# Combining the partial spectra of a Fourier-mixing kernel on VectorE, with half the matmuls in its second step

## Chip, cores and metric

The kernel runs on all 8 cores of one Trainium2 chip. Each core takes 4 of the 32 batch entries and needs nothing from the others. The metric is the device time in microseconds (us) of the slowest core. A kernel's time is the median of its runs.

## What is computed

One layer of a hybrid encoder on an input of 32 x 2048 tokens x 1024 features, cut here to what matters:

```python
h = rms_norm(x, pre_g)
p = einsum('bsd,de->bse', h, w_in)                # 2560 columns
u_a, v_a, g_a, z_b, g_b = split(p)                # 512 columns each
a = spatial_gating(gelu(u_a), gelu(v_a), w_s, b_s, ln_g, ln_b) * silu(g_a)
zg = z_b.reshape(bsz, s, 4, 128)                  # 4 groups of 128 channels
f = fft.fftn(zg, axes=(1, 3), norm="ortho").real  # 2048 positions and 128 channels
b = (einsum('bsgc,gce->bsge', f, w_f) + b_f) * silu(g_b)
y = einsum('bse,ed->bsd', concatenate([a, b], -1), w_out)
x = x + rms_norm(y, post_g)
```

The change lies in the lines of `f` and `b`: a two-dimensional Fourier transform per group, of which only the real part is kept, followed by a linear map per group.

## The kernel before

Every engine has one list of instructions, and `Sched.emit` appends to it. An engine works through its list in the order of the calls in the program, so this order of calls is the order of the work. A wait is a list of events (a semaphore and a count) given to `emit`; the engine stands at that instruction until all of them have come, and everything behind it in that list stands too.

Per batch entry a core goes through these stages:

1. Four blocks of 512 tokens (`s2_tasks`). TensorE projects the normalised and transposed tokens to z, v, u, g_b and g_a, 8 matmuls of 512 columns per tile, and ScalarE and VectorE take the results from PSUM. The gating ends each block (lines 447 to 461); its products go to `guT`, and `silu(g_b)` lies in `sgbT`.
2. The Fourier stage (`dft_tasks`, lines 477 to 557), described below.
3. The output projection (`wout_tasks`, from line 561), 16 tiles of 128 tokens with 16 matmuls each, followed by the normalisation, the residual and the store. Its first tile needs `sgbT` of all four groups.

The Fourier stage splits the 2048 positions into 4 interleaved sequences r = 0 to 3. For a group g, `a_task(g, r)` multiplies the z of that group and that sequence with cosine and sine matrices (`DA`): 4 matmuls of 257 columns for the cosine and 4 for the sine, into two PSUM banks. Only 257 of 512 frequencies are held, the rest follow by symmetry. For r = 0 and 1 ScalarE copies the two results to slots of `vnG` (lines 496 and 498). For r = 2 and 3 VectorE adds them to and subtracts them from the copies of r - 2 (lines 509 and 511), four instructions per task, of which each subtraction waits for the addition ahead of it. Eight bf16 slots per group hold these partial spectra; two groups alternate between two sets (`gbuf = g % 2`).

`b_task(g, m)` makes 512 of the 2048 output positions of a group, m = 0 to 3. It sums four products of slots and the group's matrices `WB` (cosine and sine, plain and negated) into columns 0 to 256 of a PSUM bank and four more, with the slot read backwards, into columns 257 to 511: 8 matmuls per task, 32 per group. `BSPEC` and `BSPEC_UP` (lines 518 to 526) list the pairs of matrix and slot. VectorE then adds the bias and multiplies with `sgbT` in place (line 542). The PSUM banks come from a ring of six (`pm_ring`); an A task takes two, a B task one.

All matmuls are emitted by `mm_group` (lines 351 to 359), which puts the waits of a group on its first matmul. In the profile they are therefore all on line 357 and are told apart by their tiles: `p_pM<-s_DA,s_z_sb` is an A task, `p_pM<-s_vnG,s_WB` a B task. The order of the tasks is written out by hand, and within each entry the four r or the four m follow one another:

```python
order = [("A", 0), ("A", 1), ("B", 0), ("A", 2), ("B", 1), ("A", 3), ("B", 2), ("B", 3)]
```

Two tiles `gv` of 128 x 512 float32 (`gv_ring`) serve the v tasks and the output projection and are idle in the Fourier stage. The residual's loads of x in stage 3 (line 568) go to the memory of `vnG` and wait for the last B matmul.

Of the kernel before, what the change touches and what calls it, by code (L numbers as in the profile page):

```python
# [9 lines left out]
BF16 = mybir.dt.bfloat16  # L10
AF = mybir.ActivationFunctionType
ALU = mybir.AluOpType
# [7 lines left out]
NJ = 257  # L20
# [69 lines left out]
def build_program(NB, debug=False):  # L90
# [21 lines left out]
    S = Sched()  # L112
    es = ExitStack()
    with es:
        def sb(name, shape, dt):
            return es.enter_context(nc.sbuf_tensor("s_" + name, list(shape), dt))

        def ps(name, shape, dt):
            return es.enter_context(nc.psum_tensor("p_" + name, list(shape), dt))
# [4 lines left out]
        WB = sb("WB", [128, 4, 4, 128], BF16)  # L124
# [8 lines left out]
        vnG = sb("vnG", [128, 16, 512], BF16)  # L133
# [4 lines left out]
        gv = [sb(f"gv{i}", [128, 512], F32) for i in range(2)]  # L138
        sga = [sb(f"sga{i}", [128, 512], BF16) for i in range(2)]
        pT = [ps(f"pT{i}", [128, 8, 128], BF16) for i in range(2)]  # L140
        pM = [ps(f"pM{i}", [128, 512], F32) for i in range(6)]
# [21 lines left out]
        gv_ring = Ring(2)  # L163
# [69 lines left out]
        for k in range(8):  # L233
# [6 lines left out]
                       waits=[e_ld], sem=True)  # L240
        p0, w0 = pm_ring.acquire()
        e_mmR = S.emit("pe", lambda h, p0=p0: h.matmul(pM[p0][:], lhsT=ones, rhs=guf[:, 0:512], start=True, stop=True),
                       waits=[e_ld, e_csc, w0], sem=True)
        e_cst = None
        for hh in range(4):
            e_cst = S.emit("dve", lambda h, hh=hh, p0=p0: h.scalar_tensor_tensor(
                out=cst[:, hh, :], in0=pM[p0][:, hh * 128:(hh + 1) * 128], scalar=lnb[:, hh:hh + 1], in1=cst[:, hh, :],
# [3 lines left out]
        for ci, cm in enumerate((cc, scm)):  # L251
            p1, w1 = pm_ring.acquire()
            e_mm = None
            for g in range(4):
                e_mm = S.emit("pe", lambda h, g=g, p1=p1, cm=cm: h.matmul(
                    pM[p1][:, g * 128:(g + 1) * 128], lhsT=cm, rhs=gv[1][:, g * 128:(g + 1) * 128], start=True, stop=True),
                    waits=[e_csc, e_wf, w1], sem=True if g == 3 else None)
            pv = pM[p1][:].rearrange("p (a b) -> p a b", a=4)
            e1 = S.emit("act", lambda h, pv=pv, ci=ci: h.activation(out=WB[:, :, 2 * ci, :], in_=pv, func=AF.Copy),
                        waits=[e_mm], sem=True)  # L260
            e2 = S.emit("act", lambda h, pv=pv, ci=ci: h.activation(out=WB[:, :, 2 * ci + 1, :], in_=pv, func=AF.Copy, scale=-1.0),
                        waits=[e_mm], sem=True)
# [5 lines left out]
        e_B_c = e_wb + [e_cols[3]]  # L268
# [82 lines left out]
        def mm_group(pbank_ap_list, specs, waits):  # L351
            e = None
            n = len(specs)
            for j, spec in enumerate(specs):
                oap, lhsT, rhs, st, sp_ = spec[:5]
                xw = [spec[5]] if len(spec) > 5 else []
                e = S.emit("pe", lambda h, oap=oap, lhsT=lhsT, rhs=rhs, st=st, sp_=sp_: h.matmul(oap, lhsT=lhsT, rhs=rhs, start=st, stop=sp_),  # L357
                           waits=(list(waits) + xw) if j == 0 else xw, sem=True if j == n - 1 else None)
            return e
# [117 lines left out]
        def dft_tasks(b):  # L477
            tasks = []
            g_ev = {}

            def a_task(g, r):
                gbuf = g % 2
                G = lambda j: vnG[:, gbuf * 8 + j, 0:NJ]
                p0_, w0_ = pm_ring.acquire()
                p1_, w1_ = pm_ring.acquire()
                specs = []
                for t in range(4):
                    lhsT = z_sb[:, t * 4 + r, g * 128:(g + 1) * 128]
                    specs.append((pM[p0_][:, 0:NJ], lhsT, DA[:, r, t, 0, 0:NJ], t == 0, t == 3))
                    specs.append((pM[p1_][:, 0:NJ], lhsT, DA[:, r, t, 1, 0:NJ], t == 0, t == 3))  # L490
                zw = [z_ready[(b, t, r)] for t in range(4)]
                gw = [vn_ready[("G", b, blk)] for blk in range(4)]
                e_mm = mm_group(None, specs, zw + [w0_, w1_, late["da"]])
                wprev = [g_ev.get(("B", g - 2))]
                if r < 2:
                    e0 = S.emit("act", lambda h: h.activation(out=G(2 * r), in_=pM[p0_][:, 0:NJ], func=AF.Copy),
                                waits=[e_mm] + gw + wprev, sem=True)
                    e1 = S.emit("act", lambda h: h.activation(out=G(2 * r + 1), in_=pM[p1_][:, 0:NJ], func=AF.Copy),
                                waits=[e_mm] + gw + wprev, sem=True)
                    pm_ring.release(p0_, [e0])  # L500
                    pm_ring.release(p1_, [e1])
                    g_ev[("A", g, r)] = [e0, e1]
                else:
                    src = g_ev[("A", g, r - 2)]
                    evs = []
                    for cs, pb in ((0, p0_), (1, p1_)):
                        old = 2 * (r - 2) + cs
                        new_ = 4 + 2 * (r - 2) + cs
                        e_s = S.emit("dve", lambda h, pb=pb, old=old, new_=new_: h.tensor_tensor(
                            out=G(new_), in0=pM[pb][:, 0:NJ], in1=G(old), op=ALU.add), waits=[e_mm] + src + gw + wprev, sem=True)  # L510
                        e_d = S.emit("dve", lambda h, pb=pb, old=old: h.tensor_tensor(
                            out=G(old), in0=pM[pb][:, 0:NJ], in1=G(old), op=ALU.subtract), waits=[e_s], sem=True)
                        pm_ring.release(pb, [e_d])
                        evs += [e_s, e_d]
                    g_ev[("A", g, r)] = evs
                z_ready[("A", b)] = e_mm

            BSPEC = {0: ((0, 4), (0, 6), (3, 5), (3, 7)),
# [3 lines left out]

            BSPEC_UP = {0: ((1, 0), (1, 3), (3, 1), (2, 2)),
# [3 lines left out]

            def b_task(g, m):
                gbuf = g % 2
                p, w = pm_ring.acquire()  # L530
                specs = []
                for n, (idx, slot) in enumerate(BSPEC[m]):
                    specs.append((pM[p][:, 0:NJ], WB[:, g, idx, :], vnG[:, gbuf * 8 + slot, 0:NJ], n == 0, n == 3))
                for n, (idx, slot) in enumerate(BSPEC_UP[m]):
                    specs.append((pM[p][:, NJ:512], WB[:, g, idx, :], vnG[:, gbuf * 8 + slot, 255:0:-1], n == 0, n == 3))
                aw = []
                for r in range(4):
                    aw += g_ev[("A", g, r)]
                e_mm = mm_group(None, specs, aw + [w, e_B_c])
                ks = slice(m * 512, (m + 1) * 512)  # L540
                sw = [sgb_ready[(b, m, g)]]
                e_o = S.emit("dve", lambda h: h.scalar_tensor_tensor(out=sgbT[:, g, ks], in0=pM[p][:], scalar=bfc[:, g:g + 1],
                                                                    in1=sgbT[:, g, ks], op0=ALU.add, op1=ALU.mult),
                             waits=[e_mm] + sw + [e_B_c], sem=True)
                pm_ring.release(p, [e_o])
                g_ev[("B", g)] = e_mm
                vn_ready[("B", b)] = e_mm
                sgb_ready[(b, "b", g, m)] = e_o

            order = [("A", 0), ("A", 1), ("B", 0), ("A", 2), ("B", 1), ("A", 3), ("B", 2), ("B", 3)]  # L550
            for kind, g in order:
                for j in range(4):
                    if kind == "A":
                        tasks.append(lambda g=g, j=j: a_task(g, j))
                    else:
                        tasks.append(lambda g=g, j=j: b_task(g, j))
            return tasks
# [91 lines left out]
        for b in range(NB):  # L649
# [47 lines left out]
            for t in dft_tasks(b):  # L697
                t()
# [3 lines left out]
        if debug:  # L702
# [7 lines left out]
            evs = []  # L710
# [88 lines left out]
```

How the kernel before makes its waits and increments, by code:

```python
    def replay(self, eng, h):  # L52
        seen = {}
        for fn, ws, inc in self.ops[eng]:
            need = {}
            for (s, v) in ws:
                if seen.get(s, 0) >= v:
                    continue
                need[s] = max(need.get(s, 0), v)
            items = list(need.items())
            for (s, v) in items[:-1]:
                h.wait_ge(self.semh[s], v)
                seen[s] = v
            ins = fn(h)
            if items:
                s, v = items[-1]
                ins._wait_ge(self.semh[s], v)
                seen[s] = v
            if inc is not None:
                ins.then_inc(self.semh[inc[0]], inc[1])
```

## Time and profile before

| | |
|---|---|
| median of 3 runs | 1055.53 us |
| runs | 1054.89 to 1057.53 us |
| profiled execution, span of its slowest core (core 7) | 1053.1 us |
| spans of the 8 cores in it | 1044.9 to 1053.1 us |
| TensorE busy / VectorE busy / ScalarE busy / GpSimd busy | 91% / 47% / 44% / 26% |

The profiled execution's span runs from the first to the last instruction of a core. No device time is recorded for that execution alone; the runs' median stands 2.4 us above its span. In the profile PE is TensorE's matmuls, DVE is VectorE, ACT is ScalarE and POOL is GpSimd. PEclk is the clock that was granted to TensorE as a share of 2.4 GHz. The busy time of a run of pipelined matmuls is the union of their spans; one matmul's listed duration is longer than its distance to the next.

### The profile page before, as it was taken

How to read it: one execution, taken by the hardware profiler on the slowest of the kernel's cores; microseconds unless marked ns; L12 is line 12 of the kernel's file. 1: busy time of each engine (PE TensorE's matmuls, PEld its weight loads, DVE VectorE, ACT ScalarE, POOL GpSimd, SP SyncE). 2: the span in 40 equal slices, each digit the busy share in tenths (PEclk: the TensorE clock that was granted, in tenths of full speed). 3: DMA queues.
4: the chain of work that ended last, by engine and by line, in shares of the span. 5: the costliest groups of instructions: out<-in, count | busy, mean ns of one | idle time of the engine just before them, and what ended most of it. 6: DMA issues, size and time to landing. Idle time of an engine off the chain costs nothing.

```text
span 1053.1 us, 14066 instructions; the slowest of 8 cores (1044.9 to 1053.1 us)
## 1 busy us (share of the span) xinstructions
PE 958.1 (91%) x5394; PEld 510.6 (48%) x5394; DVE 495.9 (47%) x813; ACT 465.1 (44%) x877; POOL 272.2 (26%) x584
## 2 busy tenths in 40 slices
PE   2359969989999999999999999998999999998994
PEld 1124434448444544447544444457544445447642
DVE  2342322438575334337675325227676334227674
ACT  3233546641335556461235656552234655541231
POOL 1011212320343232220243222230243323210143
PEclk8669989999999999999999999999999999999998
DMA  6950344210685212110586121210387120000386
GB/s 198 266 176 19 101 144 136 81 40 1 221 294 177 68 40 64 58 41 1 170 285 225 60 62 42 63 56 2 141 296 244 40 80 21 1 1 1 106 302 232
DMA packets 36211, 119.92 MB, mean 114 GB/s; under 512 B 4656, under 2 KB 4784, under 8 KB 36016
## 3 DMA queue, kind: packets, MB, share of 16 engines
q1 hardware_dynamic: 26928, 85.46, 26.5%
q0 software_dynamic: 9216, 33.56, 8.0%
q8 instruction: 42, 0.69, 0.3%
q14 instruction: 25, 0.20, 0.1%
HBM read 85.45 MB, written 33.55 MB: 113 GB/s over the span
## 4 chain that ended last, share of the span: by engine, by line
PE 83%; DMA 7%; DVE 4%; ACT 3%; issue 1%; SPq 1%; POOL 1%; DVEq 0%; ACTq 0%
PE p_pM L357 81%; DMA s_guT<-w_in 3%; PE p_pT L335 2%; DMA s_xbuf<-w_out 2%; DMA s_sgbT<-w_in 1%; ACT s_hT L346 1%; DVE p_pM L455 1%; DVE s_guT L457 1%; SPq L171 1%; ACT s_sga L429 1%; DMA s_vnG<-x 1%; DVE s_xb L320 1%; ACT s_xb L313 0%; DMA s_xbuf<-x 0%; DMA out<-s_vnG 0%
## 5 line engine op out<-in xcount | busy, mean ns | idle before, releaser
L357 PE MATMUL p_pM<-s_hT,s_wi 128*128 128x512 bf16 x1536 | 341.0, 379 | 0.0
L357 PE MATMUL p_pM<-s_wi,s_hT 128*128 128x512 bf16 x1024 | 234.4, 388 | 15.1 <-ACT s_hT L346 15.1
L357 PEld LDWEIGHTS p_pM<-s_hT,s_wi 128*128 128x128 bf16 x1536 | 148.5, 98 | 171.0
L357 PEld LDWEIGHTS p_pM<-s_wi,s_hT 128*128 128x128 bf16 x1024 | 107.7, 107 | 129.9 <-ACT s_hT L346 17.5
L592 ACT ACTIVATE s_gv<-p_pM 128x512 f32<-128x512 f32 x128 | 75.2, 593 | 178.6 <-PE p_pM L357 178.6
L455 DVE SCALAR_TENSOR_TENSOR p_pM<-p_pM,s_cols,s_cst 128x512 f32<-128x512 f32 x64 | 48.2, 753 | 193.8 <-PE p_pM L357 193.8
L357 PE MATMUL p_pM<-s_wo,s_guT 128*128 128x512 bf16 x512 | 121.0, 379 | 0.0
L357 PE MATMUL p_pM<-s_wo,s_sgbT 128*128 128x512 bf16 x512 | 120.9, 379 | 0.0
L596 DVE TENSOR_TENSOR s_z_sb<-p_pM,s_postg 128x512 f32<-128x512 f32 x128 | 82.4, 686 | 76.2 <-ACT s_gv L592 76.2
L431 POOL TENSOR_TENSOR s_guT<-s_guT,s_sga 128x512 bf16<-128x512 bf16 x64 | 73.6, 1152 | 162.5 <-ACT s_sga L429 162.5
L320 DVE TENSOR_SCALAR s_xb<-s_xbuf,s_stt 128x1024 bf16<-128x1024 f32 x64 | 48.0, 753 | 102.0 <-POOL s_stt L318 95.8
L612 DVE SCALAR_TENSOR_TENSOR s_vnG<-s_z_sb,s_stt,s_vnG 128x1024 f32<-128x1024 f32 x64 | 81.5, 1275 | 5.6 <-DMA s_vnG<-x 5.5
L357 PE MATMUL p_pM<-s_DA,s_z_sb 128*128 128x257 bf16 x512 | 68.6, 294 | 13.7 <-DVE s_guT L457 13.4
L357 PEld LDWEIGHTS p_pM<-s_wo,s_sgbT 128*128 128x128 bf16 x512 | 50.1, 98 | 60.4
L335 PE MATMUL p_pT<-s_ident,s_xb 128*128 128x128 bf16 x512 | 41.2, 227 | 41.5 <-DVE s_xb L320 34.8
L357 PEld LDWEIGHTS p_pM<-s_wo,s_guT 128*128 128x128 bf16 x512 | 50.1, 98 | 59.6
L379 ACT ACTIVATE s_z_sb<-p_pM 128x512 bf16<-128x512 f32 x64 | 38.2, 597 | 82.1 <-PE p_pM L357 79.8
L313 ACT ACTIVATE s_xb<-s_xbuf 128x1024 bf16<-128x1024 f32 x64 | 67.3, 1053 | 6.7 <-PE p_pT L335 5.8
L429 ACT ACTIVATE s_sga<-p_pM 128x512 bf16<-128x512 f32 x64 | 38.1, 598 | 64.1 <-PE p_pM L357 62.9
L346 ACT ACTIVATE s_hT<-p_pT 128x1024 bf16<-128x1024 bf16 x64 | 65.0, 1019 | 1.6 <-PE p_pT L335 1.6
L403 DVE TENSOR_SCALAR s_vnG<-s_gv,s_stt 128x512 bf16<-128x512 f32 x64 | 35.0, 546 | 65.0 <-POOL s_stt L401 65.0
L357 PEld LDWEIGHTS p_pM<-s_DA,s_z_sb 128*128 128x128 bf16 x512 | 51.9, 105 | 28.1 <-DVE s_guT L457 15.7
(50 smaller groups left out, 830.5 us busy)
## 6 DMA issues: line engine op xcount, KB each, us to landing
s_xbuf<-x SPq DMA_DIRECT2D x64, 512.0 KB, 3.9
s_vnG<-x SPq DMA_DIRECT2D x64, 512.0 KB, 5.4
out<-s_vnG POOLq DMA_DIRECT2D x64, 512.0 KB, 5.3
s_sgbT<-w_in SPq DMA_DIRECT2D x24, 256.0 KB, 5.7
s_guT<-w_in SPq DMA_DIRECT2D x16, 256.0 KB, 5.3
s_xbuf<-w_out SPq DMA_DIRECT2D x8, 512.0 KB, 4.4
s_DA<-da SPq DMA_DIRECT2D x1, 2064.0 KB, 14.7
s_postg<-postg_bc SPq DMA_DIRECT2D x1, 512.0 KB, 15.5
```

Of the source, the lines that this page charges most:

```text
L313: e_sq = S.emit("act", lambda h: h.activation(out=xb[q][:], in_=xbuf[s][:], func=AF.Square, accum_out=stt[:, c_ss:c_ss + 1]), waits=[e_ld, ...
L320: e_cv = S.emit("dve", lambda h: h.tensor_scalar(out=xb[q][:], in0=xbuf[s][:], scalar1=stt[:, c_r:c_r + 1], scalar2=32.0, op0=ALU.mult, op ...
L335: e_tr = S.emit("pe", lambda h, k=k: h.transpose(out=pT[t][:, k, :], in_=xb[q][:, k * 128:(k + 1) * 128], identity=ident[:]), waits=[e_cv, ...
L346: e_ev = S.emit("act", lambda h: h.activation(out=hT[hs][:, :, ii * 128:(ii + 1) * 128], in_=pT[t][:, :, :], func=AF.Copy), waits=[e_tr, h ...
L357: e = S.emit("pe", lambda h, oap=oap, lhsT=lhsT, rhs=rhs, st=st, sp_=sp_: h.matmul(oap, lhsT=lhsT, rhs=rhs, start=st, stop=sp_), waits=(li ...
L379: e_ev = S.emit("act", lambda h: h.activation(out=z_sb[:, blk * 4 + r, :], in_=pM[p][:], func=AF.Copy), waits=[e_mm, z_ready.get(("A", b - ...
L429: e_s = S.emit("act", lambda h: h.activation(out=sga[a_][:], in_=pM[p][:], func=AF.Silu), waits=[e_mm, aw], sem=True)
L431: e_m = S.emit("pool", lambda h: h.tensor_tensor(out=guT[:, e, tok], in0=guT[:, e, tok], in1=sga[a_][:], op=ALU.mult), waits=[e_s, gu_read ...
L455: e_1 = S.emit("dve", lambda h: h.scalar_tensor_tensor(out=pv, in0=pv, scalar=lng[:, hh:hh + 1], in1=cb, op0=ALU.mult, op1=ALU.add), waits ...
L592: e_sq = S.emit("act", lambda h, dh=dh, j_=j_: h.activation(out=gv[j_][:], in_=pM[pp[dh]][:], func=AF.Square, accum_out=stt[:, c_ss + dh:c ...
L596: e_a = S.emit("dve", lambda h, dh=dh, cs_=cs_: h.tensor_tensor(out=ot[:, cs_], in0=pM[pp[dh]][:], in1=postg[:, cs_], op=ALU.mult), waits= ...
L612: e_fin = S.emit("dve", lambda h: h.scalar_tensor_tensor(out=xr, in0=ot, scalar=stt[:, c_r:c_r + 1], in1=xr, op0=ALU.mult, op1=ALU.add), w ...
```

## The change

After the four A tasks of a group, a new `c_task` on VectorE adds and subtracts four pairs of slots: (4, 6), (5, 7), (3, 0) and (1, 2). This gives eight combined spectra, s0 to s3 and d0 to d3. A difference is written to a free buffer, first the idle `gv` tile read as bf16, afterwards the slot that the pair ahead no longer needs; the sum goes in place. Each of the eight instructions waits for the one ahead of it. `c_task(g)` is called from `b_task(g, 0)`. A B task then sums two products for the lower and two for the upper columns, 4 matmuls in place of 8. Its first matmul waits for all eight combinations in place of the A tasks' events. No DMA is added, removed or moved, and ScalarE's and GpSimd's lists stay the same.

```diff
+            def c_task(g):
+                gbuf = g % 2
+                free = gv[gbuf][:].bitcast(BF16)[:, 0:NJ]
+                zin = []
+                for r in range(4):
+                    zin += g_ev[("A", g, r)]
+                zin = zin + ([g_ev[("B", g - 2)]] if g >= 2 else [])
+                gwait = gv_ring.free[gbuf]
+                out = {}
+                evs = []
+                for key, ia, ib in (("0", 4, 6), ("1", 5, 7), ("2", 3, 0), ("3", 1, 2)):
+                    va = vnG[:, gbuf * 8 + ia, 0:NJ]
+                    vb = vnG[:, gbuf * 8 + ib, 0:NJ]
+                    e_d = S.emit("dve", lambda h, va=va, vb=vb, free=free: h.tensor_tensor(out=free, in0=va, in1=vb, op=ALU.subtract),
+                                 waits=zin + list(gwait) + evs[-1:], sem=True)
+                    e_s = S.emit("dve", lambda h, va=va, vb=vb: h.tensor_tensor(out=va, in0=va, in1=vb, op=ALU.add),
+                                 waits=[e_d], sem=True)
...
+                    free = vb
+                    evs += [e_d, e_s]
+                comb[g] = (out, evs)
+
+            BSPEC = {0: ((CW, "s0"), (SWN, "s1")), 1: ((CW, "d2"), (SW, "s3")),
+                     2: ((CW, "d0"), (SWN, "d1")), 3: ((CWN, "s2"), (SW, "d3"))}
...
             def b_task(g, m):
                 gbuf = g % 2
                 p, w = pm_ring.acquire()
+                if m == 0:
+                    c_task(g)
+                cm, cev = comb[g]
                 specs = []
                 for n, (idx, slot) in enumerate(BSPEC[m]):
-                    specs.append((pM[p][:, 0:NJ], WB[:, g, idx, :], vnG[:, gbuf * 8 + slot, 0:NJ], n == 0, n == 3))
+                    specs.append((pM[p][:, 0:NJ], WB[:, g, idx, :], cm[slot], n == 0, n == 1))
                 for n, (idx, slot) in enumerate(BSPEC_UP[m]):
-                    specs.append((pM[p][:, NJ:512], WB[:, g, idx, :], vnG[:, gbuf * 8 + slot, 255:0:-1], n == 0, n == 3))
-                aw = []
-                for r in range(4):
-                    aw += g_ev[("A", g, r)]
-                e_mm = mm_group(None, specs, aw + [w, e_B_c])
+                    specs.append((pM[p][:, NJ:512], WB[:, g, idx, :], cm[slot][:, 255:0:-1], n == 0, n == 1))
+                e_mm = mm_group(None, specs, cev + [w, e_B_c])
+                if m == 3:
+                    gv_ring.release(gbuf, [e_mm])
```

## Rows read from the trace of the kernel before

**Rows 1.** The page's head, its busy times and the chain that ended last.

```profile
span 1053.1 us, 14066 instructions; the slowest of 8 cores (1044.9 to 1053.1 us)
...
PE 958.1 (91%) x5394; PEld 510.6 (48%) x5394; DVE 495.9 (47%) x813; ACT 465.1 (44%) x877; POOL 272.2 (26%) x584
...
PE 83%; DMA 7%; DVE 4%; ACT 3%; issue 1%; SPq 1%; POOL 1%; DVEq 0%; ACTq 0%
```

**Rows 2.** Timeline of PE, second entry: start us, us, instructions, idle before and releaser.

```profile
469.63 1.07 PE L357 MATMUL p_pM<-s_DA,s_z_sb 128*128 128x257 bf16 x8
472.22 1.07 PE L357 MATMUL p_pM<-s_DA,s_z_sb 128*128 128x257 bf16 x8 [1.52 <-DVE s_guT L457]
475.14 5.05 PE L357 MATMUL p_pM<-s_DA,s_z_sb 128*128 128x257 bf16 x32 [1.86 <-DVE s_guT L457]
...
482.29 3.67 PE L357 MATMUL p_pM<-s_vnG,s_WB 128*128 128x257 bf16 x32
485.79 3.80 PE L357 MATMUL p_pM<-s_DA,s_z_sb 128*128 128x257 bf16 x32
489.43 3.67 PE L357 MATMUL p_pM<-s_vnG,s_WB 128*128 128x257 bf16 x32
...
496.58 7.17 PE L357 MATMUL p_pM<-s_vnG,s_WB 128*128 128x257 bf16 x64
503.59 1.89 PE L357 MATMUL p_pM<-s_wo,s_guT 128*128 128x512 bf16 x8
```

**Rows 3.** Timeline of DVE in the same stage.

```profile
477.15 0.43 DVE L509 TENSOR_TENSOR s_vnG<-p_pM,s_vnG 128x257 bf16<-128x257 f32 x1 [2.06 <-PE p_pM L357]
...
480.00 0.43 DVE L511 TENSOR_TENSOR s_vnG<-p_pM,s_vnG 128x257 bf16<-128x257 f32 x1
481.66 0.43 DVE L509 TENSOR_TENSOR s_vnG<-p_pM,s_vnG 128x257 bf16<-128x257 f32 x1 [1.23 <-PE p_pM L357]
482.13 0.43 DVE L511 TENSOR_TENSOR s_vnG<-p_pM,s_vnG 128x257 bf16<-128x257 f32 x1
482.47 0.42 DVE L509 TENSOR_TENSOR s_vnG<-p_pM,s_vnG 128x257 bf16<-128x257 f32 x1
...
484.51 0.43 DVE L511 TENSOR_TENSOR s_vnG<-p_pM,s_vnG 128x257 bf16<-128x257 f32 x1
484.86 2.71 DVE L542 SCALAR_TENSOR_TENSOR s_sgbT<-p_pM,s_cols,s_sgbT 128x512 bf16<-128x512 f32 x4
```

**Rows 4.** Groups of instructions by line and shape: busy us, mean ns of one, idle before.

```profile
L612 DVE SCALAR_TENSOR_TENSOR s_vnG<-s_z_sb,s_stt,s_vnG 128x1024 f32<-128x1024 f32 x64 | 81.5, 1275 | 5.6 <-DMA s_vnG<-x 5.5
...
L320 DVE TENSOR_SCALAR s_xb<-s_xbuf,s_stt 128x1024 bf16<-128x1024 f32 x64 | 48.0, 753 | 102.0 <-POOL s_stt L318 95.8 <-ACT s_hT L346 5.0 <-ACT s_xb L313 0.9
L457 DVE TENSOR_TENSOR s_guT<-p_pM,s_guT 128x512 bf16<-128x512 f32 x64 | 44.3, 692 | 6.5
...
L542 DVE SCALAR_TENSOR_TENSOR s_sgbT<-p_pM,s_cols,s_sgbT 128x512 bf16<-128x512 f32 x64 | 43.3, 741 | 0.0
...
L509 DVE TENSOR_TENSOR s_vnG<-p_pM,s_vnG 128x257 bf16<-128x257 f32 x64 | 27.0, 422 | 23.5 <-PE p_pM L357 23.4
...
L214 DVE TENSOR_SCALAR s_wi<-s_sgbT,s_cols 128x512 bf16<-128x512 f32 x24 | 11.7, 486 | 15.2 <-DMA s_sgbT<-w_in 14.8
```

**Rows 5.** Windows of the second entry: stretch, length, busy by engine, then PEclk, DMA share.

```profile
473.00:474.00 1.00, 0.29 (x3) 0.00 (x1) 1.00 (x2) 0.67 (x2) 0.00 (x0) 1.00 0.06 16
...
476.00:477.00 1.00, 1.00 (x6) 0.73 (x5) 0.00 (x0) 0.00 (x0) 0.00 (x0) 0.50 0.00 0
...
478.00:479.00 1.00, 1.00 (x11) 0.87 (x10) 0.97 (x4) 0.00 (x0) 0.00 (x0) 1.00 0.00 0
```

**Rows 6.** Timeline of PE, the same place in the first, third and fourth entries.

```profile
233.21 8.28 PE L357 MATMUL p_pM<-s_DA,s_z_sb 128*128 128x257 bf16 x48 [1.86 <-DVE s_guT L457]
...
716.39 7.17 PE L357 MATMUL p_pM<-s_DA,s_z_sb 128*128 128x257 bf16 x48 [1.86 <-DVE s_guT L457]
...
955.43 7.17 PE L357 MATMUL p_pM<-s_DA,s_z_sb 128*128 128x257 bf16 x48 [1.86 <-DVE s_guT L457]
```

More of the change, by code:

```diff
@@ L516, in a_task @@
                 z_ready[("A", b)] = e_mm
-            BSPEC = {0: ((0, 4), (0, 6), (3, 5), (3, 7)),
[3 rows of a table removed]
-            BSPEC_UP = {0: ((1, 0), (1, 3), (3, 1), (2, 2)),
[3 rows of a table removed]
+            CW, CWN, SW, SWN = 0, 1, 2, 3
+            comb = {}
+            def c_task(g):
[15 more added lines that the diff above has]
+                                 waits=[e_d], sem=True)
+                    out["s" + key] = va
+                    out["d" + key] = free
+                    free = vb
[3 more added lines that the diff above has]
+                     2: ((CW, "d0"), (SWN, "d1")), 3: ((CWN, "s2"), (SW, "d3"))}
+            BSPEC_UP = {0: ((CWN, "s2"), (SWN, "d3")), 1: ((CW, "d0"), (SW, "d1")),
+                        2: ((CW, "d2"), (SWN, "s3")), 3: ((CW, "s0"), (SW, "s1"))}
             def b_task(g, m):
```

6 rows, old and new, of tables (BSPEC, BSPEC_UP) are left out of this document.

## The prediction

> **What bounds the kernel now.** I read the page's busy times and its chain of waits first. TensorE is busy for 91% of the span and carries 83% of the chain that ended last [rows 1]. VectorE is busy for 47%, and that share is what makes the change look cheap. It is an average over stages, so I next read the timelines of both engines in the Fourier stage of the second batch entry.
>
> On TensorE [rows 2] the reader is to see that, from the first B task to the output projection, nothing separates the groups: B0 starts at 482.29, A2 at 485.79, B1 at 489.43, and the projection at 503.59. These 21.30 us per entry are matmuls without a gap. A B matmul costs 3.50/32 = 0.109 us, an A matmul 3.64/32 = 0.114 us. So the 128 B matmuls of an entry take 14.0 us, and A2 and A3 together 7.3 us.
>
> On VectorE [rows 3] the reader is to see how late it is. TensorE is through with A1 at 482.29, while VectorE still subtracts for A1 until 484.51 + 0.43 = 484.94, 2.65 us later. Today nobody waits for this, because B0 needs only A0's spectra, and those were done at 480.00 + 0.43 = 480.43.
>
> **The change part by part.**
>
> *Removed.* 64 B matmuls per entry at 0.109 us are 7.0 us, and over four entries 28.0 us. All of it lies on TensorE's path.
>
> *Added: the combine's own duration.* No row shows a VectorE instruction with two bf16 inputs from SBUF, so I bound it. The add and subtract with an input in PSUM take 0.422 us for 257 columns and 0.692 us for 512 (L509 and L457, [rows 4]), which is 1.06 ns per column and a fixed 0.15 us. The upper end is the same 0.43 us as there. For a lower slope, L320 and L214, which read SBUF, differ by 0.267 us for 512 columns, 0.52 ns each. With the fixed 0.15 us this gives 0.15 + 257 x 0.52 ns = 0.285 us. I take 0.285 us, because the new operands are all in SBUF and of 16 bits, and L320, at half of L457's time per column, is the nearest row that reads SBUF and writes 16 bits. L612 speaks for the upper end: it has two float32 inputs in SBUF and takes 1.275 us for 1024 columns, over 1 ns each. No gain is possible here: VectorE executes eight instructions that it did not have.
>
> *Added: their chain.* Each of the eight waits for the one ahead. A subtraction of L511 that waits for its addition starts 482.13 - 481.66 = 0.47 us after it, 0.04 more than the duration; an addition that waits for nothing starts 0.34 us after the instruction ahead [rows 3]. So a combine takes C = 8 x (0.285 + 0.04) = 2.6 us, with 8 x 0.47 = 3.8 at the upper end and 8 x (0.285 - 0.09) = 1.6 at the lower. The Trainium skill's page "VectorE: DVE Perf Modes", section "The DRAIN you can't avoid", holds that a semaphore between VectorE instructions costs nothing extra. The rows 0.47 against 0.34 do not agree with that; by that rule the sum below would be about 17 us smaller.
>
> *Moved: what B waits for.* This is the large term. `c_task(g)` is called from B's first task, so its eight instructions stand in VectorE's list behind the evictions of the A tasks that were called last, those of A(g+1), although they need only group g. B0 therefore waits from 482.29 until 484.94 + 0.04 + 2.6, and 0.05 us for TensorE's start: a stall of 5.35 us where there was none. Behind B0's first matmul TensorE's list holds A2; it could run, but stands. The four bias instructions of B0 follow the combine on VectorE and need B0 anyway. At 2.71 us for four (L542, [rows 3]) they end before A2's evictions begin. B1 behind A2 and B2 behind A3 thus meet the same 5.35 us. B3 follows B2 directly. Its combine stands behind B2's four bias instructions: the first starts 0.6 us after B2, they end at 3.3, the combine at 5.9, and B3 can start at 6.0 where TensorE is done with B2 at 1.75. That is a stall of 4.25 us. The projection needs the first bias result of B3, which is there before B3's last matmul ends, so no further wait.
>
> *Sum at full clock.* Per entry 3 x 5.35 + 4.25 + 4 x 1.75 (B) + 7.28 (A2, A3) = 34.6 us in place of 21.3: +13.3, over four entries +53.
>
> *The clock.* Two stalls of 1.52 and 1.86 us with 8 matmuls between them [rows 2] are followed by a granted clock of 0.50, the level of 1.2 GHz, while matmuls already run again; later it is back at 1.00, 2.4 GHz [rows 5]. What that costs is in the rows of the same place: 48 matmuls at full clock take 3.80 + 16 x 0.114 = 5.62 us; they took 8.28, 7.17 and 7.17 us [rows 6], and in the second entry the 32 took 5.05 in place of 3.80 [rows 2]. The costs are 2.66, 1.55, 1.55 and 1.25, mean 1.75 us. The new stalls are three times as long, so I take it that each brings the clock down and costs this mean once, between zero and 2.66. After B2's stall there are only 16 matmuls; at half clock they end 1.75 us later, the last bias instruction and with it B3 about 1.1 us later. Per entry 3 x 1.75 + 1.1 = 6.35, over four entries +25.
>
> *At nothing.* `gv` is idle in this stage, and its next user, the projection, comes after the last B matmul anyway. The loads of x wait for the last B matmul as before; SP's and GpSimd's lists do not change. If those loads were on the edge, L612 would show it: it waits 5.6 us in all of the kernel [rows 4].
>
> The sum is made against the profiled execution's span of 1053.1 us, 2.4 us under the median of 1055.53. Since every term is a difference, I add it to the median: 1055.5 + 53 + 25 = 1134 us.
>
> **The rivals.**
>
> *One column per cycle.* If the combine runs like L509 and L612, C is 3.8 and 16 combines add 16 x 1.16 = 19 us: 1153 us. L612 speaks for it, L320 against it. The Trainium skill's page "VectorE: DVE Perf Modes", section "The perf-mode tier table (the rule you actually need)", has the two-input instruction at twice the rate on bf16 in SBUF; no run here shows it yet. Chance 0.13.
>
> *The clock stays up.* Stalls as in the sum, but no loss of clock: 1109 us. Against it stands [rows 5], where far shorter stalls preceded a fall. Chance 0.12.
>
> *The chain costs nothing extra.* If each instruction follows like L509 behind L511, which waits for nothing, the pace is 0.195 us, C is 1.6, and 16 x 1.04 = 17 us go: 1117 us. The 0.47 us of the pair that waits speaks against it [rows 3]. It is what the Trainium skill's rule on semaphores, named above, would make of the chain. Chance 0.04.
>
> *The combine is taken early.* A combine needs only its own group's evictions. If VectorE took it in its idle 1.23 us ahead of A1's evictions [rows 3], the tail of 2.65 us would vanish from the wait. VectorE's own work would then bound the stage: from 477.15 four groups of evictions at 3.28, four combines at 2.6, three groups of bias instructions at 2.71 and one more at 0.74 end at 509.5, 6 us after 503.59: 1055.5 + 24 = 1079 us. The order of the calls speaks against it. Chance 0.04.
>
> *Faster.* The same mechanism with enough cover: TensorE's stalls per entry stay below the 7.0 us that the matmuls save. With none the time is 1055.5 - 28.0 = 1027 us. For it speaks only VectorE's 47%. Against it: even a combine that takes no time would leave three tails of 2.7 and one of 1.6 us, 9.8 us per entry. Chance 0.03.
>
> **How the numbers follow.** The forecast has the remaining 0.64. Its own range is 1118 to 1150, from a clock loss per stall of 0.7 to 2.66 us. Over 8 in 10 I reach down to the case without clock loss, with some room, and up past the one of one column per cycle: 1104 to 1160 us. A measurement of this kernel tells about 0.3%, 3 us, from no change. All cases but the last are slower: 0.97. Of the last I give 0.02 to faster and 0.01 to a stall that just eats the saving.
>
> **What the profile after would show.** The B matmuls' group has 256 instructions in place of 512. On TensorE each B stretch has 16 matmuls in 1.75 us at full clock, with idle time of 5.4 us ahead of B0, B1, B2 and of about 4 ahead of B3, released by VectorE's new lines. Those lines show eight instructions at 0.285 us, 0.325 apart. The granted clock reads 0.50 behind these stalls. VectorE's busy time grows by 128 x 0.285 = 36 us. The stage from B0 to the projection takes 34 to 43 us. The prediction is wrong if the first combine starts ahead of A1's evictions, if the stalls stay under 4 us, or if the clock stays at 1.00 behind them.

## The result, and the profile after

The changed kernel takes 1141.7 us (median; 1140.96 to 1145.71) against 1056.53 us for the kernel before: a ratio of 1.0803, 95% interval 1.0777 to 1.0830, or 85 us more. Each experiment below is held against further runs of the kernel before: 1056.03 us for the first four experiments, 1055.82 for the last three. In some executions the cores of one die showed a lower granted clock and the time was 4 to 16% longer; the medians given are without them. The forecast was 1134 us in a range of 1104 to 1160. Spans of the eight cores lie between 1130.8 and 1139.8 us; the rows below are of the slowest, core 5.

The page's head, busy times and chain of the changed kernel answer to [rows 1]:

```profile
span 1139.8 us, 13690 instructions; the slowest of 8 cores (1130.8 to 1139.8 us)
...
PE 969.8 (85%) x5138; PEld 504.2 (44%) x5138; DVE 538.3 (47%) x941; ACT 465.2 (41%) x877; POOL 274.8 (24%) x584
...
PE 77%; DVE 10%; DMA 6%; ACT 3%; issue 2%; SPq 1%; POOL 1%; DVEq 0%; ACTq 0%
```

TensorE has 256 instructions fewer and is yet busy for 12 us longer, since matmuls at half clock follow each other at half the pace (0.21 us apart behind the stalls, 0.109 before). VectorE's share is 47% as before, but its part of the chain rose from 4% to 10%. Whoever looks only at the busy shares sees no reason for 85 us.

TensorE's timeline of the second entry, to be held against [rows 2]:

```profile
493.59 8.20 PE L357 MATMUL p_pM<-s_DA,s_z_sb 128*128 128x257 bf16 x48 [1.86 <-DVE s_guT L457]
506.96 1.44 PE L357 MATMUL p_pM<-s_vnG,s_WB 128*128 128x257 bf16 x6 [5.17 <-DVE s_vnG L536]
...
510.34 4.94 PE L357 MATMUL p_pM<-s_DA,s_z_sb 128*128 128x257 bf16 x32
520.79 1.44 PE L357 MATMUL p_pM<-s_vnG,s_WB 128*128 128x257 bf16 x6 [5.52 <-DVE s_vnG L536]
...
524.17 4.85 PE L357 MATMUL p_pM<-s_DA,s_z_sb 128*128 128x257 bf16 x32
534.19 1.44 PE L357 MATMUL p_pM<-s_vnG,s_WB 128*128 128x257 bf16 x6 [5.17 <-DVE s_vnG L536]
...
541.15 1.47 PE L357 MATMUL p_pM<-s_vnG,s_WB 128*128 128x257 bf16 x6 [3.38 <-DVE s_vnG L536]
...
544.55 3.08 PE L357 MATMUL p_pM<-s_wo,s_guT 128*128 128x512 bf16 x8
```

The reader is to see four idle times in brackets where there was none, all released by line 536, the last instruction of a combine. TensorE was through with A1 at 501.63 (506.96 less the wait of 5.17 and the 0.16 us by which the last matmul outlasts its slot), so the stage takes 544.55 - 501.63 = 42.9 us in place of 21.3. In the four entries it takes 42.2 to 42.9 us, together 84 us more than before, and that is the difference. It also shows that the 16 B matmuls of B0 take 510.34 - 506.96 = 3.38 us, 0.21 each, and not 0.109.

VectorE's timeline ahead of B0, to be held against [rows 3]:

```profile
501.00 0.43 DVE L509 TENSOR_TENSOR s_vnG<-p_pM,s_vnG 128x257 bf16<-128x257 f32 x1 [2.00 <-PE p_pM L357]
...
503.86 0.43 DVE L511 TENSOR_TENSOR s_vnG<-p_pM,s_vnG 128x257 bf16<-128x257 f32 x1
504.20 0.29 DVE L534 TENSOR_TENSOR s_gv<-s_vnG 128x257 bf16<-128x257 bf16 x1
504.52 0.30 DVE L536 TENSOR_TENSOR s_vnG<-s_vnG 128x257 bf16<-128x257 bf16 x1
...
506.51 0.30 DVE L536 TENSOR_TENSOR s_vnG<-s_vnG 128x257 bf16<-128x257 bf16 x1
```

The eight instructions stand behind A1's evictions, 0.33 us apart, and end at 506.81; TensorE starts at 506.96. Windows around the end of this stall (the number behind the busy times is PEclk):

```profile
505.00:506.00 1.00, 0.00 (x0) 0.00 (x0) 0.90 (x4) 0.00 (x0) 0.00 (x0) 1.00 0.00 0
506.00:507.00 1.00, 0.04 (x1) 0.07 (x2) 0.74 (x3) 0.00 (x0) 0.00 (x0) 0.50 0.00 0
...
511.00:512.00 1.00, 1.00 (x6) 0.73 (x5) 0.33 (x1) 0.00 (x0) 0.00 (x0) 0.50 0.00 0
...
513.00:514.00 1.00, 1.00 (x12) 0.87 (x10) 0.00 (x0) 0.48 (x2) 0.00 (x0) 1.00 0.00 0
```

The clock falls to 0.50 (1.2 GHz) in the last microsecond of the stall, when most of the waiting is over, and stays there for over 5 us of matmuls: 6 or 7 start per us, 12 once it is back.

### The profile page after: what moved, and what is told of

Same layout as the page of the kernel before. It is cut to its first block, busy times and chain, and to the rows that moved or that the text cites. A ratio compares the mean times of both kernels' runs of the same rounds, so it can differ in the third digit from the quotient of the medians.

```text
span 1139.8 us, 13690 instructions; the slowest of 8 cores (1130.8 to 1139.8 us)
## 1 busy us (share of the span) xinstructions
PE 969.8 (85%) x5138; PEld 504.2 (44%) x5138; DVE 538.3 (47%) x941; ACT 465.2 (41%) x877; POOL 274.8 (24%) x584
## 4 chain that ended last, share of the span: by engine, by line
PE 77%; DVE 10%; DMA 6%; ACT 3%; issue 2%; SPq 1%; POOL 1%; DVEq 0%; ACTq 0%
PE p_pM L357 75%; DMA s_guT<-w_in 3%; PE p_pT L335 2%; DVE s_vnG L536 2%; DVE s_vnG L509 2%; DVE s_vnG L511 1%; DVE s_vnG L534 1%; DMA s_sgbT<-w_in 1%; DMA s_xbuf<-w_out 1%; ACT s_hT L346 1%; DVE p_pM L455 1%; DVE s_guT L457 1%; SPq L171 1%; ACT s_sga L429 1%; DMA out<-s_vnG 1%
## 5 line engine op out<-in xcount | busy, mean ns | idle before, releaser
L357 PE MATMUL p_pM<-s_wo,s_guT 128*128 128x512 bf16 x512 | 123.3, 384 | 0.0
L357 PE MATMUL p_pM<-s_vnG,s_WB 128*128 128x255 bf16 (+1 forms) x224 | 55.7, 409 | 76.4 <-DVE s_vnG L536 76.4
L357 PE MATMUL p_pM<-s_DA,s_z_sb 128*128 128x257 bf16 x512 | 79.2, 325 | 13.4 <-DVE s_guT L457 13.4
L622 POOL TENSOR_TENSOR s_stt<-s_stt 128x1 f32<-128x1 f32 x64 | 11.9, 186 | 286.7 <-ACT s_gv L615 286.6
L357 PEld LDWEIGHTS p_pM<-s_DA,s_z_sb 128*128 128x128 bf16 x512 | 58.9, 117 | 32.7 <-DVE s_guT L457 15.7
L357 PEld LDWEIGHTS p_pM<-s_vnG,s_WB 128*128 128x128 bf16 x224 | 30.6, 142 | 93.0 <-issue 65.6
```

## The experiments

**The combine earlier in VectorE's list.**

```diff
                 z_ready[("A", b)] = e_mm
+                if r == 3:
+                    c_task(g)
...
-                if m == 0:
-                    c_task(g)
```

> The combine of a group is called right after the group's last A task, so on VectorE it stands ahead of the evictions of A(g+1); nothing else differs from the changed kernel. Theory of the order (most of the stall is the tail of A(g+1)'s evictions ahead of the combine, and the combine itself): the stall ahead of B0 falls from 5.2 us to about 0.9, but VectorE then needs 3.28 (evictions) + 2.65 (combine) + 2.71 (bias) = 8.65 us per group where TensorE needs 5.4, so from B0 to the projection an entry takes about 30 us (42.9 in the changed kernel, 21.3 before): 1056.5 + 4 x 9 = 1092 us, up to 1115 if the clock still falls. Rival, that VectorE's total work bounds the stage whatever the order: no difference from the changed kernel, about 1140 us. Rival, that a hidden combine brings the saving: 1028 us.

Measured: 1094.44 us, ratio to the kernel before 1.0356 (1.0332 to 1.0379). So 47 of the 85 us hang on the place of the combine alone. The waits of TensorE in this kernel (total us, times, longest):

```profile
PE p_pM L357 <- DVE s_sgbT L565: 25.1, 11, 2.9
PE p_pM L357 <- DVE s_vnG L538: 15.6, 7, 3.5
```

The wait for the combine fell from 76.4 us (16 waits) in the changed kernel to 15.6. In its place TensorE waits 25.1 us for the bias instructions (line 565), which come behind evictions and combine and free the PSUM banks of the next A tasks. That VectorE's work bounds the stage is right too, but only after the order is mended; as the sole cause it would have shown no difference. A hidden combine does not bring the 28 us.

**Matmuls in the stalls.**

```diff
+                if m == 0:
+                    mm_group(None, [(pM[p][:], WB[:, g, 0, :], wi[:, 0, 0:512], True, True)]
+                             * (18 if g == 3 else 22), [w, e_B_c])
                 specs = []
```

> Ahead of each group's B tasks TensorE runs 22 matmuls of 512 columns (18 ahead of B3) whose result is overwritten; they need nothing of the combine and fill the stall, so the clock has no reason to fall. Work is only added. If the clock costs what the trace of the changed kernel shows (B and A stretches behind the stalls at 1.2 GHz, about 9 us per entry): 1141.7 - 37 = 1105 us, granted clock 1.00 from B0 to the projection but for the fall that is there before A1, and waits of TensorE for the combine under 1 us each. If the clock is a by-product and the time is set by VectorE alone: 1142 us. If the added 84 x 4 matmuls are paid: 1142 + 4 x 18 = 1214 us.

Measured: 1106.87 us, ratio 1.0483 (1.0459 to 1.0507). Adding 84 matmuls of 512 columns per entry makes the changed kernel 35 us faster. Its TensorE timeline and windows:

```profile
492.64 4.91 PE L357 MATMUL p_pM<-s_wi,s_WB 128*128 128x512 bf16 x22
497.87 0.83 PE L357 MATMUL p_pM<-s_vnG,s_WB 128*128 128x257 bf16 x6 [0.33 <-DVE s_vnG L536]
...
499.64 3.74 PE L357 MATMUL p_pM<-s_DA,s_z_sb 128*128 128x257 bf16 x32
...
527.10 1.89 PE L357 MATMUL p_pM<-s_wo,s_guT 128*128 128x512 bf16 x8
```

```profile
493.00:497.00 4.00, 4.00 (x21) 1.81 (x19) 3.73 (x12) 0.00 (x0) 0.00 (x0) 1.00 0.00 0
498.00:503.00 5.00, 5.00 (x47) 4.40 (x46) 2.78 (x5) 1.33 (x4) 0.00 (x0) 1.00 0.01 3
```

B0 starts 5.23 us after TensorE could, as late as in the changed kernel, but at a clock of 1.00: its 16 matmuls take 1.77 us. The stage from 492.64 to 527.10 takes 34.5 us, where the sum at full clock in the prediction has 34.6. The edit adds work and moves nothing else, so the clock is worth 34.8 us (1141.7 - 1106.87), 8.7 per entry.

**The chain of waits.**

```diff
-                    e_d = S.emit("dve", ..., out=free, in0=va, in1=vb, op=ALU.subtract),
-                                 waits=zin + list(gwait) + evs[-1:], sem=True)
+                dst = [gb[:, 0:NJ], gb[:, 258:258 + NJ], gb[:, 516:516 + NJ], sga[gbuf][:, 0:NJ]]
...
+                    evs.append(S.emit("dve", ..., out=dst[n], in0=va, in1=vb, op=ALU.subtract), waits=zin + gwait)
...
+                    evs.append(S.emit("dve", ..., out=va, in0=va, in1=vb, op=ALU.add), waits=[evs[n]])
```

> The four differences of a group go to four buffers of their own (three in the idle gv tile, one in the idle sga tile), the four sums follow in place; each sum waits for a difference four instructions back, so no instruction waits for the one ahead of it. Same place in the order, same number of instructions. Theory that a wait for the instruction ahead costs 0.13 us on VectorE (0.46 against 0.34 us in the evictions): start to start falls from 0.33 to about 0.21 us, a combine from 2.65 to 1.7 us, 16 of them give 15 us: 1126 us. Theory that a semaphore between VectorE instructions costs nothing: 0.33 us as before and 1142 us.

Measured: 1118.98 us, ratio 1.0596 (1.0576 to 1.0616), 23 us under the changed kernel. VectorE's timeline:

```profile
496.38 0.69 DVE L538 TENSOR_TENSOR s_gv<-s_vnG 128x257 bf16<-128x257 bf16 x3
496.99 0.29 DVE L538 TENSOR_TENSOR s_sga<-s_vnG 128x257 bf16<-128x257 bf16 x1
497.19 0.90 DVE L544 TENSOR_TENSOR s_vnG<-s_vnG 128x257 bf16<-128x257 bf16 x4
```

The same eight instructions, each still 0.29 us long, take 498.09 - 496.38 = 1.71 us in place of 2.61: 0.20 apart where nothing has to wait for its neighbour, 0.33 where it has. The edit also gives the differences other destinations, but the four sums go in place as before and are 0.20 apart too. Sixteen combines give 14 us by that. The other 8 us are matmuls that ran at half clock for a shorter time: in this entry the stage is 5.5 us shorter, 3.6 of them by the four combines, and the rest lies in the matmuls behind the stalls (0.3 us behind B0's, 1.3 behind B1's, 0.3 behind B3's); the 32 matmuls of A3 take 3.74 us, at full clock, where they took 4.85. The Trainium skill ("VectorE: DVE Perf Modes", "The DRAIN you can't avoid") found no extra cost of a semaphore behind each of eight tensor copies; for this chain of additions and subtractions the rows do not agree, with 0.33 against 0.20 us.

**The halved second step alone.**

```diff
-                    e_d = S.emit("dve", ...)
-                    e_s = S.emit("dve", ...)
-                    out["s" + key] = va
-                    out["d" + key] = free
+                    out["s" + key] = vnG[:, gbuf * 8 + ia, 0:NJ]
+                    out["d" + key] = vnG[:, gbuf * 8 + ib, 0:NJ]
```

> Only the halved second step: 4 matmuls per B task, no combine on VectorE; the B tasks multiply the uncombined slots, so the combination is left out of the computation, and B waits for the A tasks as before the change. Theory of the saving as predicted (matmuls at 0.109 us lie on TensorE's path): 1056.5 - 28 = 1028 us. Theory that VectorE bounds the stage once B is short (evictions 3.28 + bias 2.71 = 6.0 us per group against 5.4 of TensorE; three groups of bias and two of evictions, the tail and the first bias of B3 give 18.1 us from B0 to the projection in place of 21.3): 1056.5 - 13 = 1044 us, with TensorE waiting for PSUM banks of VectorE.

Measured: 1051.57 us, ratio 0.9958 (0.9944 to 0.9972). Both expectations are missed: the saving is 4 us, not 13 and not 28. TensorE's timeline, and VectorE's below it:

```profile
476.50 1.91 PE L357 MATMUL p_pM<-s_vnG,s_WB 128*128 128x257 bf16 x16
479.21 1.07 PE L357 MATMUL p_pM<-s_DA,s_z_sb 128*128 128x257 bf16 x8 [0.80 <-DVE s_vnG L511]
480.53 1.07 PE L357 MATMUL p_pM<-s_DA,s_z_sb 128*128 128x257 bf16 x8 [0.25 <-DVE s_sgbT L551]
481.84 1.96 PE L357 MATMUL p_pM<-s_DA,s_z_sb 128*128 128x257 bf16 x16 [0.25 <-DVE s_sgbT L551]
483.64 1.92 PE L357 MATMUL p_pM<-s_vnG,s_WB 128*128 128x257 bf16 x16
```

```profile
475.88 0.43 DVE L509 TENSOR_TENSOR s_vnG<-p_pM,s_vnG 128x257 bf16<-128x257 f32 x1 [1.23 <-PE p_pM L357]
...
479.07 2.71 DVE L551 SCALAR_TENSOR_TENSOR s_sgbT<-p_pM,s_cols,s_sgbT 128x512 bf16<-128x512 f32 x4
483.02 0.43 DVE L509 TENSOR_TENSOR s_vnG<-p_pM,s_vnG 128x257 bf16<-128x257 f32 x1 [1.23 <-PE p_pM L357]
```

B0 is through after 1.75 us, and from B0 to B1 it is 483.64 - 476.50 = 7.14 us all the same, to the hundredth what [rows 2] have. The idle times show why. A2's first task takes the two banks that A1's last evictions free, its second and third those of B0's bias instructions. The bias instructions stand behind A1's evictions, and A2's evictions cannot begin before its third task. That is a loop through six PSUM banks: from the first eviction to the bias 3.19 us (479.07 - 475.88), the bias 2.71, and 1.24 from its end to the next evictions, which is the third task with its latency; 7.14 us in all. In the kernel before VectorE has the same period (481.66 [rows 3] to 488.81, the start of its next evictions) and the same idle time of 1.23 us, and TensorE's own work is 7.08 us (3.50, and 3.58 by the next run), so that no wait stood out. My sum of VectorE's work had left out that last link.

**And the loop opened.**

```diff
-                if r < 2:
...
-                        e_s = S.emit("dve", ..., in0=pM[pb][:, 0:NJ], in1=G(old), op=ALU.add), ...)
-                        e_d = S.emit("dve", ..., in0=pM[pb][:, 0:NJ], in1=G(old), op=ALU.subtract), ...)
+                e0 = S.emit("act", lambda h: h.activation(out=G(2 * r), in_=pM[p0_][:, 0:NJ], func=AF.Copy), ...)
+                e1 = S.emit("act", lambda h: h.activation(out=G(2 * r + 1), in_=pM[p1_][:, 0:NJ], func=AF.Copy), ...)
```

> As the kernel without the combine, and ScalarE also copies the results of A's r = 2 and 3, so VectorE's additions and subtractions are left out of the computation as well; VectorE has only the bias instructions in the stage. Theory that the halved second step gained 4 us because TensorE waits for PSUM banks that VectorE frees behind its evictions (a loop of 3.28 + 2.71 us and 1.15 us of matmul and latency, 7.14 us per group): with the evictions gone the loop is open and TensorE's own 5.4 us per group bound the stage: 1056 - 28 = 1028 us. Rival, that the removed matmuls cost TensorE less than 0.109 us each or that the later stages give the gain back: 1052 us as without this edit.

Measured: 1029.33 us, ratio 0.9749 (0.9731 to 0.9767), 26 us under the kernel before. The matmuls are worth what was said, but only where VectorE does not hold the banks:

```profile
474.03 1.91 PE L357 MATMUL p_pM<-s_vnG,s_WB 128*128 128x257 bf16 x16
475.78 3.74 PE L357 MATMUL p_pM<-s_DA,s_z_sb 128*128 128x257 bf16 x32
479.36 1.91 PE L357 MATMUL p_pM<-s_vnG,s_WB 128*128 128x257 bf16 x16
```

From B0 to B1 it is 5.33 us, TensorE's own 1.75 + 3.58, without an idle time.

**A version that beats both.**

```diff
+                k1 = tt(gp, V[2], V[0], ALU.subtract, zin)
+                k2 = tt(xp, V[3], V[1], ALU.subtract, zin)
+                k3 = tt(V[0], V[2], V[0], ALU.add, [k1])
+                k4 = tt(V[1], V[3], V[1], ALU.add, [k2])
+                k5 = tt(V[2], gp, xr, ALU.subtract, [k3])
+                k6 = tt(V[3], V[0], V[1], ALU.subtract, [k4])
+                k7 = tt(gp, gp, xr, ALU.add, [k5])
+                k8 = tt(V[0], V[0], V[1], ALU.add, [k6])
```

Here `V` are the four pairs of slots that ScalarE has copied, `gp` and `xp` two idle buffers, and `xr` is `xp` with its pair reversed. Each waits for an instruction two back.

> The whole computation with the halved second step and less VectorE work per group: ScalarE copies all eight A results of a group, VectorE makes the sums and differences of both levels in eight instructions on pairs of slots (128 x 2 x 257, bf16, SBUF), none of which waits for the one ahead, and a group's combine stands behind the bias instructions of the group before it (the last one ahead of B2's). By the pace of the combines so far (0.21 us for 257 columns) a pair takes about 0.34 us, 8 of them 2.7 us, with 2.71 of bias 5.4 us per group in place of 8.65: B0 to the projection about 18.5 us in place of 21.3, 1056 - 11 = 1045 us, if the stalls left (under 1 us) do not bring the clock down. Rival, that pairs do not run at two columns per ns (0.57 us each): 7.3 us per group, 1060 us.

Measured: 1042.51 us, ratio 0.9868 (0.9850 to 0.9885), 13 us under the kernel before, and the stage takes 18.6 us (478.71 to 497.29) in place of 21.3. That is 10.8 us over four entries; where the other 2 come from is open. Its VectorE timeline:

```profile
476.45 0.76 DVE L522 TENSOR_TENSOR s_vnG<-s_vnG 128x514 bf16<-128x514 bf16 x2
477.13 0.42 DVE L522 TENSOR_TENSOR s_vnG<-s_gv,s_xb 128x514 bf16<-128x514 bf16 x1
477.47 0.42 DVE L522 TENSOR_TENSOR s_vnG<-s_vnG 128x514 bf16<-128x514 bf16 x1
```

A pair of slots takes 0.42 us, 0.34 apart as expected, so both levels of a group cost 2.7 us of VectorE where evictions and combine cost 3.28 + 2.65; the copies went to ScalarE.

**Bias and gate partly on ScalarE and GpSimd.**

```diff
+                if m < 2:
                     e_o = S.emit("dve", ...)
+                else:
+                    e_t = S.emit("act", ..., out=sga[a_][:], in_=pM[p][:], func=AF.Identity, bias=bfc[:, g:g + 1]), ...)
+                    e_o = S.emit("pool", ..., out=sgbT[:, g, ks], in0=sgbT[:, g, ks], in1=sga[a_][:], op=ALU.mult), ...)
```

> As lean, and of the bias and gate instructions of a B group two of four go to ScalarE (bias) and GpSimd (gate). VectorE then needs 2.7 + 1.35 = 4.1 us per group, TensorE 5.4: TensorE bounds the stage up to B3, which still waits for its combine. About 17 us from B0 to the projection: 1056 - 17 = 1039 us. Rival, that GpSimd's instructions slow VectorE's pairs or come late for the PSUM banks: no better than lean, 1045 us or more.

Measured: 1042.44 us, ratio 0.9871 (0.9855 to 0.9887): no better, as the rival has it. Its timeline (VectorE's and GpSimd's rows):

```profile
478.88 2.69 POOL L568 TENSOR_TENSOR s_sgbT<-s_sgbT,s_sga 128x512 bf16<-128x512 bf16 x2 [14.74 <-ACT s_sga L565]
479.18 2.68 DVE L522 TENSOR_TENSOR s_vnG<-s_vnG 128x514 bf16<-128x514 bf16 x2
481.78 0.42 DVE L522 TENSOR_TENSOR s_vnG<-s_gv,s_xb 128x514 bf16<-128x514 bf16 x1
```

While GpSimd runs its two products, two of VectorE's pairs take 2.68 us in place of 0.76. In this entry that happens in two of the four combines. The 1.9 us lost there exceed the 1.3 us of bias work moved away, and TensorE waits 1.3 us for each of the two combines.

## Why the prediction was right, and where it was off

*What bounds the stage.* Right: the combine stands behind A(g+1)'s evictions, and TensorE stands still. The predicted stalls of 5.35 us ahead of B0, B1 and B2 measured 5.17, 5.52 and 5.17; B3 started 6.96 us after B2 (541.15 - 534.19), predicted 6.0 + 1.1. That the order is the larger cause was shown by the early combine.

*The combine's duration and chain.* Right: 0.29 to 0.30 us (predicted 0.285), 0.33 apart (0.325), 2.6 us in all. The rival of one column per cycle is out. Here the tier table of "VectorE: DVE Perf Modes" in the Trainium skill agrees: 257 columns take 0.298 us and 514 take 0.427, 0.50 ns per column, against the 1.06 ns derived from [rows 4] for an input in PSUM. VectorE's busy time grew by 42.4 us, predicted 36: the combines' instructions are 38.0 of it, and the bias instructions list 4.4 us more. The rival of a chain without extra cost is out as well: 0.33 against 0.20 us.

*The clock.* The mechanism was right and the size off. The step that failed is "I take it that each brings the clock down and costs this mean once", 1.75 us. From the start of B0 to the end of A2's matmuls it is 520.79 - 5.52 - 0.16 - 506.96 = 8.15 us, where 1.75 + 3.64 were to be; the loss is 2.8 us, and 2.7 for B1 and A3; in the other entries it is 2.4 to 2.8. In the second entry of the kernel before, matmuls resumed at 475.14 and the clock was back by 478 [rows 2, 5], under 3 us of work at 1.2 GHz. Here they resume at 506.96 and the clock is back at 512.8 (0.58 in the window from 512), 5.9 us of work at 1.2 GHz, and about half of that is lost. The largest of the four losses before, 2.66 us [rows 6], was the better guide than their mean. Why the clock came back later here is not shown, and the length of the stall does not settle it: in the unchained run stalls of 4.3 to 4.6 us cost 1.3 to 2.7 us by the same reckoning. The term is 35 us by the filled stalls, predicted 25. The sum at full clock, predicted +53, is 1106.87 - 1056.03 = 51 us. Together 86, measured 85. The upper end of the forecast's own range, 1150, is a few us above what a loss of 2.66 us per stall gives in that sum (1145 to 1147).

*The removed matmuls.* As a term of the sum they were right, because TensorE's 16 matmuls stand on the path behind each stall. As a gain of its own the step "All of it lies on TensorE's path" was wrong: alone they give 4 us. The gapless timeline of [rows 2] was read as bound by TensorE only, while a loop of 7.14 us, as long as TensorE's work per group to 0.06 us, ran through VectorE and the PSUM banks. So the rival "Faster", priced at 1027 us, could not have come about even without a combine, with VectorE's evictions as they were.

*The combine taken early.* Priced at 1079 us; with that order it took 1094. The price had VectorE's work without a gap. In the run VectorE idles ahead of later evictions, since A's matmuls wait for banks behind the bias instructions. The stalls left bring the clock down again: in the second entry, around one of 2.90 us with shorter ones of 0.78 and 0.98 ahead of it, it is 0.50 from 496 to 502 us.

## What to carry to other kernels

A busy share of 47% says nothing about the place in an engine's list at which new work is put: ask what stands ahead of it there, and move it in front of work that nobody waits for yet. Before counting matmuls as saved, look for a loop through the PSUM banks (evictions, the instructions that free banks, the matmuls that need them) and compare its length with TensorE's; when both are equal, no wait shows it. A long stall of TensorE (5.2 us here) costs its length and then the matmuls behind it at half clock: here 35 us on top of the 51 that the change costs at full clock.

## What was not expected of the hardware

Extra matmuls made a kernel faster: 84 of 512 columns per entry, put where TensorE had to wait anyway, kept the granted clock at 1.00 and took 35 us off.

Two VectorE instructions on bf16 in SBUF that overlap two GpSimd products on SBUF took 2.68 us in place of 0.76, until the products were done. The Trainium skill's page "SBUF — State Buffer", section "Who interferes with whom", has a VectorE instruction with two SBUF inputs and a GpSimd instruction that reads SBUF exclude each other; the rows agree. GpSimd's own products took 1.27 us on average in this run, against 1.15 for products of the same shape in the kernel before.

Stalls of much the same length had different prices in the unchained run: behind a stall of 4.26 us the clock was still at 0.50 after 5 us of matmuls, behind the next, of 4.61 us, it was back after 3. What decides this was not tried.
